# Inputs and weights of an encoder layer laid out in memory in the pieces that are transferred

## What was changed

Each of x, ada_w, w_in, w_out, w_up and w_down is given to the kernel as an array [piece, partition, chunk of 128 rows, column] in place of a matrix of rows. A transfer then reads one contiguous run per partition: 16 KB for a piece of ada_w, w_in or w_out, 8 KB for half a block of x, 4 KB for w_up and 11 KB for w_down, where it read runs of 2 KB (512 columns) or 512 B (128 columns). The tiles in SBUF, the queues, the order of the issues and every wait are as before; the host makes the arrays. The x stored and read again (x2d) and the output keep their layout.

```diff
@@ -131,14 +131,15 @@
     def din(name, shape):
         return nc.dram_tensor(name, list(shape), F32, kind="ExternalInput").ap()
 
-    xT = din("xT", [D, S])
+
+    x_p = din("x_p", [4, 128, 8, 512])
     cT = din("cT", [128, 8])
-    ada_w = din("ada_w", [D, 6 * D])
+    ada_p = din("ada_p", [12, 128, 8, 512])
     ada_bT = din("ada_bT", [128, 48])
     n1g = din("n1g", [128, 8])
     n2g = din("n2g", [128, 8])
     nfg = din("nfg", [128, 8])
-    w_in = din("w_in", [D, 2560])
+    win_p = din("win_p", [5, 128, 8, 512])
     cw = din("cw", [128, 16])
     cb = din("cb", [128, 4])
     wa_bd = din("wa_bd", [128, 512])
@@ -149,21 +150,15 @@
     tnear = din("tnear", [128, 8 * 256])
     tfar = din("tfar", [128, 8])
     ident = din("ident", [128, 128])
-    w_out = din("w_out", [D, D])
-    w_up = din("w_up", [D, 2 * DFF])
+    wout_p = din("wout_p", [2, 128, 8, 512])
+    wup_p = din("wup_p", [2 * NFC, 128, 8, 128])
     fcw = din("fcw", [128, 44 * 3])
     fcb = din("fcb", [128, 44])
-    w_down = din("w_down", [DFF, D])
+    wdn_p = din("wdn_p", [8, 128, NFC, 128])
     outT = nc.dram_tensor("outT", [D, S], F32, kind="ExternalOutput").ap()
     x2d = nc.dram_tensor("x2d", [D, S], F32, kind="Internal").ap()
 
-    ada_v = ada_w.rearrange("(kc p) n -> p kc n", p=128)
-    win_v = w_in.rearrange("(kc p) n -> p kc n", p=128)
-    wout_v = w_out.rearrange("(kc p) n -> p kc n", p=128)
-    wup_v = w_up.rearrange("(kc p) n -> p kc n", p=128)
-    x_v = xT.rearrange("(kc p) n -> p kc n", p=128)
     x2_v = x2d.rearrange("(kc p) n -> p kc n", p=128)
-    wdn_v = w_down.rearrange("(kc p) n -> p kc n", p=128)
 
     off = [B0]
 
@@ -312,7 +307,7 @@
 
         def load_xn(t):
             for k in range(2):
-                h.dma_start(out=xn[t][:, 4 * k:4 * k + 4, :], in_=x_v[:, 4 * k:4 * k + 4, cols(t)]).then_inc(sem["x%d" % (2 * t + k)], 16)
+                h.dma_start(out=xn[t][:, 4 * k:4 * k + 4, :], in_=x_p[t, :, 4 * k:4 * k + 4, :]).then_inc(sem["x%d" % (2 * t + k)], 16)
 
         load_xn(0)
         load_xn(1)
@@ -329,7 +324,7 @@
 
         def load_x(t):
             for k in (0, 4):
-                h.dma_start(out=xb[t][k // 4][:], in_=x_v[:, k:k + 4, cols(t)]).then_inc(sem["xr%d" % t], 16)
+                h.dma_start(out=xb[t][k // 4][:], in_=x_p[t, :, k:k + 4, :]).then_inc(sem["xr%d" % t], 16)
 
         def store_x2(t):
             for k in (0, 4):
@@ -383,15 +378,15 @@
         e = Lane(h, sem)
 
         def weights(slot, src, i):
-            h.dma_start(out=wring[slot][:], in_=src[:, :, i * 512:(i + 1) * 512]).then_inc(sem["w%d" % slot], 16)
+            h.dma_start(out=wring[slot][:], in_=src[i]).then_inc(sem["w%d" % slot], 16)
 
         for i in range(4):
-            weights(i, ada_v, i)
-        weights(4, win_v, 0)
+            weights(i, ada_p, i)
+        weights(4, win_p, 0)
         e.wait_ge("x7", 16)
         e.wait_ge("mod_mm", 4)
         for i in range(4):
-            weights(i, win_v, i + 1)
+            weights(i, win_p, i + 1)
         h.dma_start(out=wabd[:], in_=wa_bd[:, :]).then_inc(sem["wab"], 16)
         h.dma_start(out=wxbd[:], in_=wx_bd[:, :]).then_inc(sem["wxb"], 16)
         h.dma_start(out=ident_bf[:], in_=ident[:, :]).then_inc(sem["idn"], 16)
@@ -403,7 +398,7 @@
                 e.wait_ge("ip_mm", 32)
             else:
                 e.wait_ge("mod_mm", i - 1)
-            weights(4 if i % 2 == 0 else 0, ada_v, i)
+            weights(4 if i % 2 == 0 else 0, ada_p, i)
 
         def rg_product(u):
 
@@ -425,7 +420,7 @@
         late_ada(8)
         rg_product(1)
         e.wait_ge("ip_mm", 48)
-        weights(1, wout_v, 0)
+        weights(1, wout_p, 0)
         late_ada(9)
         rg_product(2)
         late_ada(10)
@@ -433,19 +428,18 @@
         late_ada(11)
         rg_product(4)
         e.wait_ge("ip_mm", 64)
-        weights(2, wout_v, 1)
+        weights(2, wout_p, 1)
         rg_product(5)
         rg_product(6)
         rg_product(7)
 
         def load_u(n):
-            c0 = n % 2 * DFF + n // 2 * 128
             if n >= NU:
                 e.wait_ge("up_mm", up_count(n - NU, 1))
-            h.dma_start(out=uring[n % NU][:], in_=wup_v[:, :, c0:c0 + 128]).then_inc(sem["u%d" % (n % NU)], 16)
+            h.dma_start(out=uring[n % NU][:], in_=wup_p[n % 2 * NFC + n // 2]).then_inc(sem["u%d" % (n % NU)], 16)
 
         def load_d(m):
-            h.dma_start(out=wd[m][:], in_=wdn_v[:, :, m * 128:(m + 1) * 128]).then_inc(sem["wd%d" % m], 16)
+            h.dma_start(out=wd[m][:], in_=wdn_p[m]).then_inc(sem["wd%d" % m], 16)
 
         def gate_product(f, k):
             e.wait_ge("silu", 2 * f + k + 1)
@@ -1182,16 +1176,22 @@
     return np.ascontiguousarray(v.reshape(-1, 128).T)
 
 
+def _pieces(w, n):
+
+    w = np.asarray(w, np.float32)
+    return np.ascontiguousarray(w.reshape(w.shape[0] // 128, 128, w.shape[1] // n, n).transpose(2, 1, 0, 3))
+
+
 def prep_shared(ada_w, ada_b, norm1_g, w_in, rnn_conv_w, rnn_conv_b, rg_wa, rg_ba, rg_wx, rg_bx,
                 rg_lambda, rel_bias, w_out, norm2_g, w_up, ffn_conv_w, ffn_conv_b, w_down, final_g):
     f = np.float32
     sh = {}
-    sh["ada_w"] = np.ascontiguousarray(np.asarray(ada_w[0], f))
+    sh["ada_p"] = _pieces(ada_w[0], 512)
     sh["ada_bT"] = _fm(ada_b[0])
     sh["n1g"] = _fm(norm1_g[0])
     sh["n2g"] = _fm(norm2_g[0])
     sh["nfg"] = _fm(final_g)
-    sh["w_in"] = np.ascontiguousarray(np.asarray(w_in[0], f))
+    sh["win_p"] = _pieces(w_in[0], 512)
     cwv = np.asarray(rnn_conv_w[0], f)
     sh["cw"] = np.ascontiguousarray(cwv.reshape(4, 4, 128).transpose(2, 1, 0).reshape(128, 16))
     sh["cb"] = _fm(rnn_conv_b[0])
@@ -1215,12 +1215,12 @@
     sh["tnear"] = np.ascontiguousarray(rb[:, idx].transpose(1, 0, 2).reshape(128, 8 * 256))
     sh["tfar"] = np.ascontiguousarray(np.broadcast_to(rb[None, :, 256], (128, 8)))
     sh["ident"] = np.eye(128, dtype=f)
-    sh["w_out"] = np.ascontiguousarray(np.asarray(w_out[0], f))
-    sh["w_up"] = np.ascontiguousarray(np.asarray(w_up[0], f))
+    sh["wout_p"] = _pieces(w_out[0], 512)
+    sh["wup_p"] = _pieces(w_up[0], 128)
     fw = np.asarray(ffn_conv_w[0], f)
     sh["fcw"] = np.ascontiguousarray(fw.reshape(3, 44, 128).transpose(2, 1, 0).reshape(128, 132))
     sh["fcb"] = _fm(ffn_conv_b[0])
-    sh["w_down"] = np.ascontiguousarray(np.asarray(w_down[0], f))
+    sh["wdn_p"] = _pieces(w_down[0], 128)
     return sh
 
 
@@ -1233,7 +1233,7 @@
     in_maps = []
     for b in range(NCORE):
         m = dict(shared)
-        m["xT"] = np.ascontiguousarray(np.asarray(x[b], np.float32).T)
+        m["x_p"] = _pieces(np.asarray(x[b], np.float32).T, 512)
         m["cT"] = _fm(c[b])
         in_maps.append(m)
     nc = build_program()
```

## The program it belongs to

```python
# x: (8, 2048, 1024) float32; D_MODEL 1024, D_FF 2816, chunks of 64 frames
mod = silu(c) @ ada_w + ada_b                      # ada_w: 1024 x 6144
sh1, sc1, g1, sh2, sc2, g2 = split(mod, 6)
h = modulate(rmsnorm(x, norm1_g), sh1, sc1)
xr, gr, q, k, v = split(h @ w_in)                  # w_in: 1024 x 2560
y_rnn = rg_lru_group(xr, gr, ...)                  # conv of 4 taps, gated linear scan
y_att = chunk_attention_group(q, k, v, rel_bias)   # 8 heads of 64, a band of 9 chunks
x = x + g1 * (concat(y_rnn, y_att) @ w_out)        # w_out: 1024 x 1024
h = modulate(rmsnorm(x, norm2_g), sh2, sc2)
ug, uv = split(causal_dwconv(h @ w_up, ...))       # w_up: 1024 x 5632
x = x + g2 * ((silu(ug) * uv) @ w_down)            # w_down: 2816 x 1024
out = rmsnorm(x, final_g)
```

## Where the time went without the edit

| what | us |
|---|---|
| time, median of 3 runs (lowest to highest) | 881.72 (881.62 to 882.57) |
| the profiled execution's own time | 881.41 |
| its span on the slowest core, core 1 | 879.7 |
| spans of the 8 cores | 875.3 to 879.7 |
| TensorE matmul busy | 788.5 (90%) |
| VectorE busy | 520.5 (59%) |
| ScalarE busy | 427.3 (49%) |
| GpSimd busy | 254.2 (29%) |

### One profiled run, no edit

The page is one execution under the profiler, slowest core; times in us unless marked ns, Lnnn a source line. Parts: engine busy times, 40 slices in busy tenths (PEclk is TensorE's granted clock), DMA queues, the critical chain, the costliest instruction groups (busy, mean ns, idle before and its releaser), DMA issues.

```text
span 879.7 us, 11863 instructions; the slowest of 8 cores (875.3 to 879.7 us)
## 1 busy us (share of the span) xinstructions
PE 788.5 (90%) x4099; PEld 351.9 (40%) x4099; DVE 520.5 (59%) x616; ACT 427.3 (49%) x519; POOL 254.2 (29%) x193
## 2 busy tenths in 40 slices
PE   0348999999789989888999999999999999999993
PEld 0123445454333333333444444444444444444441
DVE  1537697756533476767877777777777722114243
ACT  1237467777776757638454454544545412113111
POOL 2002003331215343440544535445354350000001
PEclk9999999999999999999999999999999999999997
DMA  9999927966831104139743333433334099003732
GB/s 174 191 248 164 153 35 110 139 94 152 209 31 49 48 1 167 74 70 256 128 44 37 37 37 38 46 37 37 37 37 41 8 88 199 7 1 107 180 96 95
DMA packets 112185, 81.42 MB, mean 93 GB/s; under 512 B 71680, under 2 KB 91520, under 8 KB 112000
## 3 DMA queue, kind: packets, MB, share of 16 engines
q0 software_dynamic: 88608, 37.52, 36.8%
q1 hardware_dynamic: 23520, 43.15, 15.9%
HBM read 101.40 MB, written 16.78 MB: 134 GB/s over the span
## 4 chain that ended last, share of the span: by engine, by line
PE 78%; DVE 5%; DMA 5%; issue 4%; ACT 3%; POOL 2%; another core or an unknown queue 1%; DVEq 0%; ACTq 0%; POOLq 0%
PE psum L685 33%; PE psum L705 15%; PE psum L532 11%; PE psum L621 5%; DMA wring<-ada_w 5%; PE psum L607 3%; PE psum L586 2%; PE psum L589 2%; PE psum L535 2%; DVE yt L1102 1%; DVE xn L968 1%; PE psum L643 1%; PE psum L514 1%; DVE xb L1074 1%
## 5 line engine op out<-in xcount | busy, mean ns | idle before, releaser
L685 PE MATMUL psum<-h,uring 128*128 128x512 bf16 x1408 | 304.9, 379 | 2.6 <-ACT h L879 1.6
L685 PEld LDWEIGHTS psum<-h,uring 128*128 128x128 bf16 x1408 | 137.5, 98 | 169.6 <-issue 4.6
L705 PE MATMUL psum<-gbuf,wd 128*128 128x512 bf16 x704 | 156.8, 379 | 0.9 <-POOL gbuf L455 0.5
L532 PE MATMUL psum<-hy,wring 128*128 128x512 bf16 x512 | 115.9, 385 | 9.1 <-DMA wring<-w_in 7.1
L455 POOL TENSOR_TENSOR gbuf<-cg,cv 128x1024 bf16<-128x1024 f32 x44 | 103.9, 2363 | 21.0 <-DVE cv L1133 20.5
L705 PEld LDWEIGHTS psum<-gbuf,wd 128*128 128x128 bf16 x704 | 68.7, 98 | 84.4 <-issue 1.8
L912 ACT ACTIVATE cg<-psum,prm 128x1024 f32<-128x1024 f32 x44 | 53.0, 1204 | 92.0 <-PE psum L685 92.0
L863 ACT ACTIVATE pbuf<-psum 128x1024 bf16<-128x1024 f32 (+1 forms) x112 | 77.0, 701 | 42.4 <-PE psum L589 41.6
L1146 DVE SCALAR_TENSOR_TENSOR x2b<-psum,prm,x2b 128x512 f32<-128x512 f32 x32 | 23.8, 750 | 116.5 <-PE psum L705 111.1
L839 ACT ACTIVATE sq<-x2b 128x512 bf16<-128x512 f32 x32 | 20.1, 630 | 134.5 <-DVE x2b L1146 134.4
L445 POOL DMA_DIRECT2D uring<-w_up x44 | 39.8, 905 | 150.1 <-PE psum L685 150.1
(11 more groups left out here) (107 smaller groups left out, 830.4 us busy)
## 6 DMA issues: line engine op xcount, KB each, us to landing
wring<-ada_w POOLq DMA_DIRECT2D x12, 1024.0 KB, 11.3
uring<-w_up POOLq DMA_DIRECT2D x44, 256.0 KB, 4.4
xn<-xT SPq DMA_DIRECT2D x8, 1024.0 KB, 16.5
xb<-xT SPq DMA_DIRECT2D x8, 1024.0 KB, 9.1
x2d<-xb SPq DMA_DIRECT2D x8, 1024.0 KB, 7.0
x2b<-x2d SPq DMA_DIRECT2D x8, 1024.0 KB, 13.6
outT<-x2b SPq DMA_DIRECT2D x32, 256.0 KB, 3.4
wd<-w_down POOLq DMA_DIRECT2D x8, 704.0 KB, 25.3
```

Of the source, the lines that this page charges most:

```text
L532: mm = h.matmul(bank(i % 3), w[:, kc, mc * 128:(mc + 1) * 128], hy[:, kc, cols(t)], start=kc == 0, stop=kc == 7)
L685: mm = h.matmul(bank(b), uring[n % NU][:, kc, :], h2[:, kc, cols(t)], start=kc == 0, stop=kc == 7)
L705: mm = h.matmul(bank(d % 4), wd[m][:, kc, :], gbuf[kc][:, cols(t)], start=kc == 0, stop=kc == NFC - 1)
```

## On the chip

New time over old: 1.0071, so slower.

| kernel | median us (lowest to highest) | ratio to before (95% interval) |
|---|---|---|
| before, beside this run | 882.14 (881.62 to 882.95) | 1 |
| after | 888.91 (887.59 to 914.11) | 1.0071 (1.0051 to 1.0091) |

The change makes the kernel 0.7% slower, against a forecast of 876.5 us. The profiled execution took 889.15 us, and its slowest core, core 4, spans 887.4 us at a granted clock of 0.981.

The account below looks back on a forecast made before the run. The prediction took the kernel, where the change acts, as bound by transfers only at its start, and by PE from 87 us on. Sum: 881.7 - 4.6 - 0.7 = 876.4 us, say 876.5, range 867 to 883.

Parts of the forecast that it names:

- Cheaper transfers in the later stages are worth nothing: From 87 us on PE is the limit, so cheaper w_up, w_down, w_out and late adaLN transfers gain nothing.
- Longer runs save 10% of the first stretch: At the start, in the 45.91 us stretch for the adaLN weights, longer contiguous runs save 10%, 4.6 us.
- The 260 GB/s that the prediction began with: Until 50.3 us the core reads four weight pieces and two blocks of x, 12 MB in 46 us.
- 4.6 us of the adaLN wait: Saving claimed on the opening 45.91 us stretch for the adaLN weights, 10% of it.
- 0.7 us of the w_in wait: The 7.1 us wait for the first piece of w_in, behind the adaLN stretch, shrinks by 10%.
- The way to a slower kernel that the prediction named: At the start, 16 KB weight runs against 8 KB x runs: x and parameters 4 us later, 886 us; slower: 0.10.
- The floor named at 47.2 us: Small parameters, queued behind x, land then; VectorE waits 3.7 us; a faster weight queue alone would win only 3 us.
- The forecast gain: Whole kernel: 4.6 and 0.7 us off 881.7 us, giving 876.4; faster by over 0.2% had chance 0.66.

## Review

### Why the prediction was wrong

The main cause: two DMA queues fill the engines at the start, that of the sync engine with x and the small parameters and that of GpSimd with the weights, and each gets bytes in proportion to the length of its contiguous runs. The change took x from runs of 2 KB to 8 KB and the weights from 2 KB to 16 KB. While both were loading, 1 MB of x came every 9.3 us in place of 6.6, and a weight piece (2 MB read) every 9.4 us in place of 12.3: x went from about half of the traffic to a third. The last half of the two blocks of x that the start needs landed at 50.9 us in place of 34.6, the first projection matmul started at 64.6 us in place of 58.65, and the kernel took 0.71% longer (interval 0.51 to 0.91%), 888.9 us. With weight runs of 8 KB, as long as those of x, x landed at 35.6 us and the kernel was level with the one before (ratio 1.0008). With weight runs of 16 KB against 2 KB of x, x had its first half at 40.9 us and the ratio was 1.0131. With weight runs of 2 KB against 8 KB of x, x was complete at 23.9 us, and the first piece of w_in became the late one (ratio 1.0052).

- The Trainium skill, "DMA: Bandwidth & Descriptors", section "Queues, rings and completion order", says that an engine "round-robins between the queue rows it has work for, at *packet* granularity". The traces agree in that the two queues got about equal numbers of runs while both were loading: the MB of x to the MB of weights were 1 to 1.1 with runs of 2 and 2 KB, 1 to 2 with 8 and 16, 1 to about 9 with 2 and 16, and about 4 to 1 with 8 and 2. The same section puts a typical packet at 9 to 17 descriptors. Whether a turn is one run or several, the runs here do not show; the shares still grow with the run between 8 and 16 KB.
- "Cheaper transfers in the later stages are worth nothing": right. With all of x and the first five weight pieces in the old layout and all else in pieces, the kernel took 881.1 us, ratio 0.9986. The long stretch of the up projection was 288.5 us in each.
- "Longer runs save 10% of the first stretch": the size was about right. From 5 to 48 us the engines wrote 199 GB/s before and 209 GB/s after, at a DMA share of 1.09 and 1.00 (lines below). A written byte of the weights stands for two read. With x at 4.2 MB in that time before and about 3.9 MB after, I estimate about 300 and 328 GB/s read, 9% more. The 260 GB/s that the prediction began with is too low, since it leaves out the fifth weight piece, which was being read in the same time.
- The step that failed is the next one: that this rate shortens the chain, 4.6 us of the adaLN wait and 0.7 us of the w_in wait, as if all 14 MB came sooner together. The rate is shared, and the chain needs x, the small parameters and the weights, each by its own time. The weights got more than all of the gain (the fourth adaLN piece landed at 41.5 us in place of 50.3), and x paid. Nobody could use the early weights, since in VectorE's program three of the four modulation pieces stand behind the products of the second block of x.
- The way to a slower kernel that the prediction named was the true one: long weight runs against shorter x runs, and x late. It was priced at 4 us later for x and 886 us, with a chance of 0.10. x was 16 us later. Shares by the length of the runs would have come near: 4 MB at a third of the traffic end when 12 MB have moved, which at the prediction's 260 GB/s is about 46 us after the start of loading, where 4 MB at a half end when 8 MB have, after 31 us. That the first figure meets the 50.9 us is in part luck. 14 MB had moved by then, at a higher rate, because the first half of x took 20.5 us from its issue and each later one 9.3; the runs do not show why the first one lags.
- The delay of 16 us costs only 6 at the first tile, because x had slack. Before, it was ready at 34.6 us and used from 52.2 us. After, statistics, eight products on VectorE and three modulation pieces follow it one by one, from 50.9 to 63.6 us, so its use starts 11.4 us later. Of these, 5.5 us come back, since the first tile no longer waits for w_in (7.1 us before).
- The floor named at 47.2 us, the small parameters behind x, is real, and it is what kept equal runs from winning: they came at 54.2 us there. With them in one transfer they landed at 39.2 us, and the kernel took 876.3 us, ratio 0.9935 (0.9919 to 0.9951). The first piece of w_in landed at 52.0 us with equal runs alone and at 53.2 us with the packing, in place of 58.4, and with both the first tile started at 53.88 us. The forecast gain exists, but it needed equal shares and a short parameter load, and the change had neither. The same packing on the changed kernel gave 889.3 us, so the parameters were not its trouble. Packing alone on the kernel before was not run. Its first tile waited for w_in (58.4 us) and not for the parameters; the engines wrote 143 GB/s beside the small loads (34.6 to 47.2 us) and 169 GB/s after them, so I estimate that w_in would have landed at most 2 us earlier.

Busy time by stretch from 5 to 48 us, before and then after (the columns end with the granted clock, DMA share and GB/s):

```profile
5.00:48.00 43.00, 9.64 (x94) 4.40 (x95) 15.38 (x27) 8.74 (x15) 1.12 (x2) 1.00 1.09 199
```

```profile
5.00:48.00 43.00, 6.59 (x44) 2.44 (x44) 8.76 (x15) 5.96 (x9) 0.00 (x0) 1.00 1.00 209
```

The first tile started 5.95 us later and the up projection 7.22 us. The other 1.3 us are lost in the first two projection tiles, sixteen matmuls. The timeline of TensorE before, then after:

```profile
58.65 6.07 PE L532 MATMUL psum<-hy,wring 128*128 128x512 bf16 x16 [7.14 <-DMA wring<-w_in]
```

```profile
64.60 7.34 PE L526 MATMUL psum<-hy,wring 128*128 128x512 bf16 x16 [1.65 <-ACT hy L745]
```

Before, w_in came last and all inputs lay ready, so the matmuls started 0.43 us apart. After, the first four inputs come from ScalarE one by one (eight in 5.75 us, 0.72 us each) while the tile runs, and the first matmuls start 0.70 us apart. That is 0.8 of the 1.3 us; the rest is not split further. When the two tiles are done, at 71.93 us against 64.71, the 7.2 us are complete. Left open is the last 0.5 us between the up projection and the end.

### What to carry to other kernels

Where two queues load at once and the engines are full, the length of the contiguous runs sets who gets the bandwidth; a change of layout is a change of priority, so work out for each tensor when it lands, not only when all bytes have landed. Keep the runs of queues that must share evenly equally long. Longer runs for one queue alone bring its tensor early and make the other's late: with x alone in pieces the wait moved to w_in (ratio 1.0052). Many small loads each pay for the other queue's long runs, so pack them into one where the chain waits for them; where it does not, as in the changed kernel, packing gave nothing.

### What the runs showed of the hardware that was not expected

Ten small loads, 116 KB in all, can take longer than 1 MB of x when the other queue has long runs. After the last half of x, the parameters (ten transfers of 128 rows of 16 to 528 bytes) took 12.6 us more against weight runs of 2 KB (34.6 to 47.2 us) and 18.6 us against runs of 8 KB (35.6 to 54.2 us); one transfer of 928 B per partition took 4 us (35.3 to 39.2 us). The landing of each load shows the price. Against runs of 8 KB the first four landed at 39.5, 42.9, 46.5 and 49.6 us, 3.1 to 4.0 us each, whatever their 2 to 8 KB; the other six followed within 4.6 us as the last weight piece landed (52.0 us). Against runs of 2 KB one landed every 0.9 to 2.4 us. An estimate by turns gives the same: if the 128 rows are spread evenly over the 16 engines, each has 8 of them, and 8 weight runs of 8 KB on one engine, at a sixteenth of the 330 GB/s that both queues read together while x loaded (1 MB of each in 6.4 us), take 3.2 us. Runs of 2 KB would take 0.8 us.

They also hold up the engine that issues them. The timeline of the sync engine in the kernel after:

```profile
14.79 8.41 SPq L316 DMA_DIRECT2D prm<-n2g  x1
...
39.84 7.62 SPq L316 DMA_DIRECT2D prm<-fcb  x1
```

The first issues of this queue, at 1 to 3 us, took 0.4 us each; these take 8 us, so the next blocks of x could not be asked for before 48.52 us. With one packed transfer they were issued at 41.42 us, though that won no time (889.3 us).

On GpSimd, the issue of a weight transfer took 0.55 us in place of 0.89 (w_up: 544 against 887 ns in the median), and of w_down 0.56 in place of 1.37 us. The time of the kernel does not show it.
